# Norms, queries and the embedding moved to other places in the order of a two-layer mixer and expert kernel

## Chip, cores and metric

The kernel runs as one program on one core of a Trainium2 chip. The time is device microseconds of one launch. Before the change it took 3446.77 us, the median of three runs (3446.35 to 3449.32).

## What is computed

Two equal layers over 512 tokens of width 1024, all in float32:

```
z = x @ w_in;  mix = concat(retention, dilated attention, mLSTM of slices of z)
x1 = LayerNorm(alpha * x + mix @ w_out)
qry = x1 @ wq                                    # 8 heads, two halves of 128
sc  = qry . keys                                 # 128 keys for each half
16 best of each half, 16 best of their 256 sums -> 16 rows of 16384, gate g = softmax
y   = sum over heads and k of gelu(x1 . expert_u[row]) * g * expert_v[row]
e   = sigmoid(x1 @ ple_wg + ple_bg) * (p @ ple_wp)
x   = LayerNorm(alpha * x1 + y + e)
```

Each token reads its own 8 x 16 rows of `expert_u` and of `expert_v`, 4 KB each. That is 2048 gathers of 128 rows (512 KB) over both layers.

## The kernel before

A layer has a mixer part and an expert part. The tokens stand in four blocks of 128. In the expert part the unit is a pair n = 8 x block + head, with 16 rows k: U(n,k) and V(n,k) are the gathers of the k-th chosen row of `expert_u` and `expert_v` for the 128 tokens of the block.

Everything is written by hand: each engine has its own list of steps and waits on semaphores for the others. The order on the engines around the change:

- **GpSimd** issues all gathers in one order: U of pair 0, half of U of pair 1, V of pair 0, the rest of U of pair 1, and then U(n+1,k), V(n,k) in turn. There are eight slots for U and eight for V. U(n,k) waits until the dot product of the U row eight places earlier is done, V(n,k) until the V row eight places earlier is used.
- **VectorE** does one dot product per U row (L1077). Between them stand pieces of other work: the layer norms of blocks 2 and 3 (`LN1_AT`), the top-16 search of later pairs (`halves_step`, `pairs_step`), `weights(n-1, 1)` behind dot 1 and `weights(n, 0)` behind dot 9 (L1109), which wait for a gelu, the embedding's part (`PLE_ROW`), and in pairs 2 to 7 every fourth V row: V(n-1,8) is added behind dot 11 of pair n (L1126).
- **ScalarE** does for each pair: gelu of dots 0 to 7, eight diagonals (L622, a weight on the diagonal of a 128 x 128 matrix), gelu of dots 8 to 15, eight diagonals, the copies of queries and scores out of PSUM (L642, L657), and in even pairs the softmax of two later pairs (`choice`, L604).
- **PE** multiplies a diagonal by a V row and adds into PSUM (L1627), and does queries (L1433), scores (L1448 and L1454), the embedding (L1588 to L1592) and transposes (L1412, L1601).
- **SyncE** loads the weights of query m when query m-2 is done, into one of two buffers.

Queries are taken in two forms. ("q", (h, 0)) is head h for block 0 alone (128 tokens); ("q", (h, 1)) is head h for blocks 1 to 3 (384 tokens), done in pair h + 2 (`REST_AT`). `MIXER_STEPS` is the order of the mixer part, `pair_steps(n)` gives what pair n has on PE and ScalarE beside its V rows, and each engine walks both.

## Time and profile before

| | us |
|---|---|
| median of the runs | 3446.77 |
| profiled execution, its own time | 3447.63 |
| its span, first to last instruction | 3445.8 |
| PE busy | 2920.6 (85%) |
| VectorE busy | 2160.6 (63%) |
| GpSimd busy | 1983.9 (58%) |
| ScalarE busy | 688.7 (20%) |
| gathers' share of 16 DMA engines | 78.9% |

Busy time is summed over the whole span, in which stages with different limits stand one behind the other: the mixers from 0 to about 300 us and from 1720 to about 2020 us, the expert parts behind them. In a timeline, a number in brackets is the time for which the engine stood idle before the row, and the name behind it what ended that time. A row with a count is a merged run of instructions. In the page and its answers PE, DVE, ACT, POOL and SP are TensorE, VectorE, ScalarE, GpSimd and SyncE.

### The profile page before, as it was taken

The numbers are of one execution on the slowest core, as the hardware profiler recorded it, in microseconds if no ns is written. First come the engines' busy times: TensorE is split into PE (matmuls) and PEld (weight loads), VectorE is DVE, ScalarE is ACT, GpSimd is POOL, SyncE is SP. The second block draws the span as 40 slices with busy tenths as digits, with TensorE's granted clock in tenths as the row PEclk, the third lists the DMA queues.
The fourth block names the chain that finished last, engine by engine and source line by source line (L and its number), as shares of the span: only waits on it lengthen the run. The fifth ranks groups of instructions, "written<-read, shape, count | busy, mean of one in ns | idle before, by whom it ended". The sixth has DMA issues, their size and how long they took to land.

```text
span 3445.8 us, 26089 instructions
## 1 busy us (share of the span) xinstructions
PE 2920.6 (85%) x7696; PEld 1287.8 (37%) x7696; DVE 2160.6 (63%) x5012; ACT 688.7 (20%) x1722; POOL 1983.9 (58%) x2100
## 2 busy tenths in 40 slices
PE   8999888888778989877799998888887789798776
PEld 4555533343223323322245554333432233233222
DVE  1436777776666767775514367777766676676754
ACT  1231211111112212121112312111211122121210
POOL 0002476667776767777500135766677767677775
PEclk9999999999999999999999999999999999999999
DMA  4215999999999999999832069999999999999998
GB/s 142 75 49 186 345 407 404 405 398 408 407 409 406 406 407 400 407 409 409 336 135 73 32 212 353 406 405 405 396 409 407 410 402 408 404 403 405 409 409 333
DMA packets 360801, 1174.43 MB, mean 341 GB/s; under 512 B 36946, under 2 KB 75986, under 8 KB 360404
## 3 DMA queue, kind: packets, MB, share of 16 engines
q0 software_dynamic: 294912, 1073.87, 78.9%
q1 hardware_dynamic: 63284, 98.59, 8.2%
q8 instruction: 61, 1.00, 0.1%
q10 hardware_dynamic: 2464, 0.31, 0.1%
q14 instruction: 80, 0.66, 0.0%
HBM read 1170.54 MB, written 2.10 MB: 340 GB/s over the span
## 4 chain that ended last, share of the span: by engine, by line
PE 39%; DMA 32%; POOL 17%; issue 7%; DVE 4%; ACT 1%; DVEq 0%; ACTq 0%; SPq 0%; POOLq 0%
DMA arena<-in_peer_v,rows 22%; PE bank L1627 12%; POOL arena L569 9%; DMA arena<-in_peer_u,rows 8%; POOL arena L560 8%; PE bank L1433 5%; PE bank L1406 5%; PE yv L1406 4%; PE bank L1588 3%; PE yv L1564 2%; DVE arena L1077 2%; PE yv L1484 1%; PE bank L1564 1%; PE bank L1592 1%; DMA arena<-in_w_in 1%
## 5 line engine op out<-in xcount | busy, mean ns | idle before, releaser
L1627 PE MATMUL bank<-arena 128*128 128x512 f32 x3840 | 1867.2, 624 | 454.1 <-DMA arena<-in_peer_v,rows 436.9
L1077 DVE CUSTOM_DVE_ANT_0 arena<-arena,xps 128x1024 f32<-128x1024 f32 x1024 | 1245.9, 1219 | 757.7 <-DMA arena<-in_peer_u,rows 744.5
L1627 PEld LDWEIGHTS bank<-arena 128*128 128x128 f32 x3840 | 696.2, 194 | 1608.5 <-DMA arena<-in_peer_v,rows 811.4
L569 POOL DMA_INDIRECT arena<-in_peer_v,rows x1024 | 974.4, 952 | 470.3 <-issue 241.2
L560 POOL DMA_INDIRECT arena<-in_peer_u,rows x1024 | 972.2, 949 | 455.1 <-issue 276.6
L622 ACT ACTIVATE arena<-keep,arena 128x128 f32<-128x128 f32 x960 | 294.4, 388 | 698.7 <-DVE arena L1109 688.4
L610 ACT ACTIVATE arena<-arena 128x8 f32<-128x8 f32 x128 | 27.0, 211 | 1301.5 <-DVE arena L1077 1301.5
L1433 PE MATMUL bank<-xT,arena 128*128 128x128 f32 (+1 forms) x1024 | 227.8, 381 | 1.9 <-ACTq L762 1.5
L1406 PE MATMUL bank<-arena,xT 128*128 128x512 f32 (+1 forms) x448 | 190.1, 581 | 6.3 <-DMA arena<-in_w_in 4.2
L1433 PEld LDWEIGHTS bank<-xT,arena 128*128 128x128 f32 x1024 | 156.0, 191 | 75.7 <-issue 9.6
L1406 PE MATMUL yv<-arena,xT 128*128 128x512 f32 (+1 forms) x320 | 133.5, 572 | 0.0
L1406 PEld LDWEIGHTS bank<-arena,xT 128*128 128x128 f32 x448 | 85.9, 195 | 101.7 <-issue 92.7
L546 POOL TENSOR_TENSOR arena<-arena,normg 128x256 f32<-128x256 f32 x8 | 5.8, 724 | 191.0 <-ACTq L734 191.0
L1588 PE MATMUL bank<-arena,xT 128*128 128x512 f32 x256 | 112.5, 592 | 0.0
L1406 PEld LDWEIGHTS yv<-arena,xT 128*128 128x128 f32 x320 | 61.2, 196 | 62.9 <-issue 61.2
L1077 DVE DVE_READ_ACCUMULATOR2_ANT arena<- 128x1 f32 x1024 | 84.2, 82 | 0.0
L542 POOL MEMSET arena<- 128x3 f32 x8 | 0.4, 100 | 142.5 <-PE xps L1502 142.5
L1588 PEld LDWEIGHTS bank<-arena,xT 128*128 128x128 f32 x256 | 48.6, 190 | 61.2 <-issue 61.2
L1564 PE MATMUL yv<-arena,xT 128*128 128x512 f32 x160 | 69.6, 592 | 0.0
L537 POOL TENSOR_TENSOR arena<-arena 128x512 f32<-128x512 f32 x8 | 10.1, 1263 | 95.4 <-DVEq L1163 95.4
L1126 DVE SCALAR_TENSOR_TENSOR yv<-arena,yv 128x1024 f32<-128x1024 f32 x46 | 58.9, 1280 | 1.3
L610 ACT ACT_TABLE_LOAD x42 | 53.9, 1283 | 1.5
(288 smaller groups left out, 1908.4 us busy)
## 6 DMA issues: line engine op xcount, KB each, us to landing
arena<-in_peer_wq SPq DMA_DIRECT2D x32, 1024.0 KB, 15.4
arena<-in_w_in SPq DMA_DIRECT2D x12, 2048.0 KB, 8.1
arena<-in_peer_u,rows POOLq DMA_INDIRECT x1024, 11.2
arena<-in_peer_v,rows POOLq DMA_INDIRECT x1024, 11.2
arena<-in_w_out SPq DMA_DIRECT2D x4, 2048.0 KB, 8.1
arena<-in_ple_wg SPq DMA_DIRECT2D x4, 2048.0 KB, 20.4
arena<-in_mixer SPq DMA_DIRECT2D x2, 2112.0 KB, 19.7
ln<-in_ln SPq DMA_DIRECT2D x8, 512.0 KB, 7.8
```

The lines of the kernel that those rows point to most:

```text
L560: e.indirect_dma_start(urow[i % UR], None, a["peer_u"], bass.IndirectOffsetOnAxis(ap=rows[:, n % RR, k:k + 1], axis=0)).then_inc(u_in[i % ...
L569: e.indirect_dma_start(vrow[i % VR], None, a["peer_v"], bass.IndirectOffsetOnAxis(ap=rows[:, n % RR, k:k + 1], axis=0)).then_inc(v_in[i % ...
L610: e.activation(act_d[:, lo:hi], dots[:, n % 2, lo:hi], ACT.Gelu).then_inc(gelu_done, 1)
L622: e.activation(diag[:, k, :], ident, ACT.Copy, scale=wgt[:, n % 2, k:k + 1]).then_inc(diag_ready, 1)
L1077: e.tensor_tensor_reduce(r, r, xps[:, :], 1.0, 0.0, ALU.mult, ALU.add, dots[:, n % 2, k:k + 1]).then_inc(u_free, 1)
L1126: e.scalar_tensor_tensor(yv[:, :], vrow[i % VR], w, yv[:, :], ALU.mult, ALU.add).then_inc(v_added, 1)
L1406: ins = e.matmul(ps[:, 0:w], xT[:, k, i * P:(i + 1) * P], wt[:, k, :], start=(k == 0), stop=(k == KT - 1))
L1433: ins = e.matmul(ps[:, at:at + hi - lo], wq[m % 2][:, k, n * P:(n + 1) * P], xT[:, k, lo:hi], start=(k == 0), stop=(k == KT - 1))
L1484: ins = e.matmul(ps[:, :], wt[:, k, i * P:(i + 1) * P], xT[:, k, :], start=(k == 0), stop=(k == KT - 1))
L1564: ins = e.matmul(ps[:, :], xT[:, k, b * P:(b + 1) * P], wt[:, k % 4, side * 512:(side + 1) * 512], start=(k == 0), stop=(k == KT - 1))
L1588: e.matmul(ps[:, :], xT[:, k, b * P:(b + 1) * P], wg[:, k, :], start=(k == 0), stop=False)
L1627: ins = e.matmul(bank[m][:, :], diag[:, k, :], vrow[i % VR][:, m * 512:(m + 1) * 512], start=(h == 0 and k == 0), stop=(h == PH - 1 and k ...
```

## The change

It changes no arithmetic, only places in the order:

- The mix of block 0 is transposed and projected first. The mixes of blocks 1 and 2 are transposed behind that, mix 3 behind query 0. Projections 2 to 7 stand behind the first two scores.
- Queries and scores 4 and 5 of block 0 stand ahead of head 0's V rows (pair 0), 6 and 7 ahead of pair 1's. Before, all four stood ahead of pair 1's.
- The layer norm of block 1 moves from behind pair 0's dots to behind dot 1 of pair 1, those of blocks 2 and 3 from dots 1 and 4 of pair 1 to dots 2 and 5 of pair 2. The transposes of blocks 1 to 3 move from pair 1 to pair 2, and the square roots on ScalarE with the norms.
- The queries of blocks 1 to 3 (pairs 2 to 9) and the embedding (pairs 16 to 24) move on PE from ahead of the pair's V rows to behind V row 7, their scores behind V row 10. On ScalarE their copies stay where they were. The embedding's add on VectorE moves from behind dot 5 to behind dot 10.

The orders below come from the two programs; line numbers are those of each file (a line of the new one is some lines off from the same line of the old).

On PE, before, from the last projections on: L1564 is a projection, L1433 a query, L1448 its score, L1627 V rows (two matmuls each), L1601 the transposes of blocks 1 to 3.

```order
L1564 MATMUL bank<-arena,xT 128x512 x16
L1564 MATMUL yv<-arena,xT 128x512 x8
L1433 MATMUL bank<-xT,arena 128x128 x16
L1448 MATMUL bank<-arena 128x128 x2
L1433 MATMUL bank<-xT,arena 128x128 x16
L1448 MATMUL bank<-arena 128x128 x2
L1627 MATMUL bank<-arena 128x512 x32
```

And now (L1561, L1430, L1445, L1622 are the same things):

```order
L1561 MATMUL bank<-arena,xT 128x512 x16
L1561 MATMUL yv<-arena,xT 128x512 x8
L1430 MATMUL bank<-xT,arena 128x128 x16
L1445 MATMUL bank<-arena 128x128 x2
L1430 MATMUL bank<-xT,arena 128x128 x16
L1445 MATMUL bank<-arena 128x128 x2
L1430 MATMUL bank<-xT,arena 128x128 x16
L1445 MATMUL bank<-arena 128x128 x2
L1430 MATMUL bank<-xT,arena 128x128 x16
L1445 MATMUL bank<-arena 128x128 x2
L1622 MATMUL bank<-arena 128x512 x32
L1430 MATMUL bank<-xT,arena 128x128 x16
```

Queries and scores 4 and 5 stand ahead of the first 32 matmuls of V rows.

On PE, before, pairs 1 to 4: L1433 with 384 columns is a query of blocks 1 to 3, L1454 its score.

```order
L1448 MATMUL bank<-arena 128x128 x2
L1601 MATMUL bank<-keep,x 128x128 x24
L1627 MATMUL bank<-arena 128x512 x32
L1433 MATMUL bank<-xT,arena 128x384 x16
L1454 MATMUL bank<-arena 128x128 x6
L1627 MATMUL bank<-arena 128x512 x24
L1433 MATMUL bank<-xT,arena 128x384 x16
```

And now (L1598, L1622, L1430, L1451):

```order
L1622 MATMUL bank<-arena 128x512 x32
L1598 MATMUL bank<-keep,x 128x128 x24
L1622 MATMUL bank<-arena 128x512 x12
L1430 MATMUL bank<-xT,arena 128x384 x16
L1622 MATMUL bank<-arena 128x512 x4
L1451 MATMUL bank<-arena 128x128 x6
L1622 MATMUL bank<-arena 128x512 x20
L1430 MATMUL bank<-xT,arena 128x384 x16
L1622 MATMUL bank<-arena 128x512 x4
```

Three quarters of a pair's rows are PE's in these pairs, so 12 matmuls are the rows up to 7, and 4 are rows 9 and 10; query and score stand between them.

On ScalarE, now, pairs 2 and 3 (L623 diagonals, L643 copies of a query, L658 copies of scores, L605 choices, L611 gelu):

```order
L623 ACTIVATE arena<-keep,arena 128x128 x6
L643 COPY arena<-bank 128x384 x2
L658 COPY arena<-bank 128x3x128 x2
L605 ACT_TABLE_LOAD
L605 ACTIVATE arena<-arena 128x16 x2
L611 ACT_TABLE_LOAD
L611 ACTIVATE arena<-arena 128x8
L623 ACTIVATE arena<-keep,arena 128x128 x6
L611 ACTIVATE arena<-arena 128x8
```

This piece reads the same as before but for its line numbers: pair 2's diagonals, its copies, the choices, the gelu of pair 3's first dots, pair 3's diagonals. Nothing of it moved; what its copies wait for on PE did.

```diff
--- before.py
+++ after.py
@@ -66,7 +66,8 @@
 VHALF = (NB * PH - 1) * TOPK
 SR, RR, PC = 5, 6, D // 2
 HALF = TOPK // 2
-WEIGHT_ROW, VLAG, PLE_ROW = 1, 3, 5
+WEIGHT_ROW, VLAG, PLE_ROW = 1, 3, 10
+MID_ROW, S_ROW = 7, 10
 
 
 MIXER_STEPS = (
@@ -83,18 +84,17 @@
        ("ml_vo", 2), ("att_tp", 3), ("att_pv", 2), ("ml_s", 0), ("ml_vo", 3), ("att_pv", 3), ("ml_t", 0),
        ("ret_g", 0), ("ml_pv", 0), ("ml_pv", 1), ("ml_s", 1), ("ret_g", 1), ("ml_t", 1),
        ("ret_g", 2), ("ml_pv", 2), ("ml_pv", 3), ("ml_norm", 0), ("ret_g", 3)]
-    + [("mix_tr", b) for b in range(NB)]
-
-
-    + [("out", 0), ("out", 1), ("out", 2), ("x1_tr", 0), ("q", (0, 0)), ("s", (0, 0)), ("q", (1, 0)), ("s", (1, 0)),
-       ("out", 3), ("out", 4), ("out", 5), ("out", 6), ("out", 7),
+    + [("mix_tr", 0), ("out", 0), ("out", 1), ("mix_tr", 1), ("mix_tr", 2), ("x1_tr", 0),
+       ("q", (0, 0)), ("mix_tr", 3), ("s", (0, 0)), ("q", (1, 0)), ("s", (1, 0)),
+       ("out", 2), ("out", 3), ("out", 4), ("out", 5), ("out", 6), ("out", 7),
        ("q", (2, 0)), ("s", (2, 0)), ("q", (3, 0)), ("s", (3, 0))]
 )
 
 PAIRS = NB * PH
 SPANS = {0: (0, P), 1: (P, SEQ), 2: (0, SEQ)}
 OUT_AT = {4: 5, 9: 6, 14: 7}
-LN1_AT = {1: 2, 4: 3}
+LN1_AT = {(1, 1): 1, (2, 2): 2, (2, 5): 3}
+X1_AT = 2
 REST_AT = {n + (3 if FIRST == 6 else 2): n for n in range(FIRST)}
 PLE_AT = {16: 0, 17: 1, 18: 2, 19: 3, 21: 4, 22: 5, 23: 6, 24: 7}
 LN_AT = {26: 0, 27: 1, 28: 2}
@@ -103,9 +103,10 @@
 def pair_steps(n):
 
     steps = []
-    if n == 1:
-        for h in range(4, FIRST):
+    if n in (0, 1):
+        for h in (4 + 2 * n, 5 + 2 * n):
             steps += [("q", (h, 0)), ("s", (h, 0))]
+    if n == X1_AT:
         steps += [("x1", b) for b in range(1, NB)]
     if n in (1, 2) and FIRST + n - 1 < PH:
         steps += [("q", (FIRST + n - 1, 2)), ("s", (FIRST + n - 1, 2))]
@@ -769,9 +770,6 @@
                             choice(1)
                             gelu(0, 0)
                             gelu(0, 1)
-                        elif i == (3, 0):
-                            e.wait_ge(var_ready, 4)
-                            e.sqrt(rstd[:, 0:1], rstd[:, 0:1]).then_inc(std_ready, 1)
                         copy_q(i)
                     elif step == "s":
                         copy_s(i)
@@ -779,12 +777,10 @@
                 for n in range(PAIRS):
                     steps = pair_steps(n)
                     if n == 1:
-                        for b in range(2, NB):
-                            if b == NB - 1:
-                                copy_q((4, 0))
-                                copy_s((4, 0))
-                            e.wait_ge(var_ready, 3 + b)
-                            e.sqrt(rstd[:, 0:1], rstd[:, 0:1]).then_inc(std_ready, 1)
+                        e.wait_ge(var_ready, 4)
+                        e.sqrt(rstd[:, 0:1], rstd[:, 0:1]).then_inc(std_ready, 1)
+                    if n > 0:
+                        gelu(n, 0)
                     for step, i in steps:
                         if step == "x1":
                             for m in range(2):
@@ -792,12 +788,10 @@
                                 e.copy(xT[:, 4 * m:4 * m + 4, i * P:(i + 1) * P], src).then_inc(work_freed("x1", i, m), 1)
                             e.drain()
                             e.sem_inc(x1T_ready, 1)
-                        elif step == "q" and i[1] != 1 and i != (4, 0):
+                        elif step == "q" and i[1] != 1:
                             copy_q(i)
-                        elif step == "s" and i[1] != 1 and i != (4, 0):
+                        elif step == "s" and i[1] != 1:
                             copy_s(i)
-                    if n > 0:
-                        gelu(n, 0)
                     diagonals(n, 0)
                     if n > 0:
                         gelu(n, 1)
@@ -807,6 +801,10 @@
                         e.wait_ge(var_ready, 3 + NB + LN_AT[n])
                         e.sqrt(rstd[:, 0:1], rstd[:, 0:1]).then_inc(std_ready, 1)
                     diagonals(n, 1)
+                    if n == X1_AT - 1:
+                        for b in range(2, NB):
+                            e.wait_ge(var_ready, 3 + b)
+                            e.sqrt(rstd[:, 0:1], rstd[:, 0:1]).then_inc(std_ready, 1)
                     for step, i in steps:
                         if step == "q" and i[1] == 1:
                             copy_q(i)
@@ -1077,11 +1075,11 @@
                         e.tensor_tensor_reduce(r, r, xps[:, :], 1.0, 0.0, ALU.mult, ALU.add, dots[:, n % 2, k:k + 1]).then_inc(u_free, 1)
                         if n == 0 and k in OUT_AT:
                             add_out(OUT_AT[k])
+                        if (n, k) in LN1_AT:
+                            e.drain()
+                            first_norm(LN1_AT[n, k])
                         if n == 1:
-                            if k in LN1_AT:
-                                e.drain()
-                                first_norm(LN1_AT[k])
-                            elif k >= 8:
+                            if k >= 8:
                                 halves_step([4, 5], 2 * (k - 8), i + 1)
                                 halves_step([4, 5], 2 * (k - 8) + 1, i + 1)
                         elif n % 2 == 1 and n + 4 < PAIRS:
@@ -1366,7 +1364,6 @@
                 for n in range(PAIRS):
                     dot_products(n)
                     if n == 0:
-                        first_norm(1)
                         weights(n, 0)
                         weights(n, 1)
                         halves_first([2, 3])
@@ -1605,14 +1602,12 @@
                     for step, i in pair_steps(n):
                         if step == "x1":
                             x1_transposes(i)
-                        elif step == "q":
+                        elif step == "q" and i[1] != 1:
                             if i[1] != 0:
                                 e.wait_ge(x1T_ready, NB)
                             query(i)
-                        elif step == "s":
+                        elif step == "s" and i[1] != 1:
                             score(i)
-                        elif step == "ple":
-                            embedding(i)
                     b, h = divmod(n, PH)
                     if h == 0 and b >= 1:
                         e.wait_ge(y_added, b)
@@ -1626,6 +1621,13 @@
                         for m in range(2):
                             ins = e.matmul(bank[m][:, :], diag[:, k, :], vrow[i % VR][:, m * 512:(m + 1) * 512], start=(h == 0 and k == 0), stop=(h == PH - 1 and k == (TOPK - 2 if b == NB - 1 else TOPK - 1)))
                         ins.then_inc(v_free, 1)
+                        if k == MID_ROW and n in REST_AT:
+                            e.wait_ge(x1T_ready, NB)
+                            query((REST_AT[n], 1))
+                        elif k == S_ROW and n in REST_AT:
+                            score((REST_AT[n], 1))
+                        elif k == MID_ROW and n in PLE_AT:
+                            embedding(PLE_AT[n])
                 end_layer(e, l)
```

## Rows read from the trace of the kernel before

**Rows 1.** The page's 40 slices: GB/s that the DMA engines moved.
```profile
GB/s 142 75 49 186 345 407 404 405 398 408 407 409 406 406 407 400 407 409 409 336 135 73 32 212 353 406 405 405 396 409 407 410 402 408 404 403 405 409 409 333
```

**Rows 2.** The page's chain that ended last, by engine.
```profile
PE 39%; DMA 32%; POOL 17%; issue 7%; DVE 4%; ACT 1%; DVEq 0%; ACTq 0%; SPq 0%; POOLq 0%
```

**Rows 3.** The page's groups: the dot products on VectorE.
```profile
L1077 DVE CUSTOM_DVE_ANT_0 arena<-arena,xps 128x1024 f32<-128x1024 f32 x1024 | 1245.9, 1219 | 757.7 <-DMA arena<-in_peer_u,rows 744.5
```

**Rows 4.** Busy time by stretch: each engine's, granted PE clock, DMA share, GB/s.
```profile
380.00:430.00 50.00, 39.89 (x207) 26.57 (x205) 28.90 (x79) 11.40 (x29) 19.60 (x22) 0.93 0.86 308
549.00:593.00 44.00, 35.29 (x93) 16.46 (x92) 30.31 (x73) 9.31 (x24) 29.74 (x32) 0.96 1.03 405
...
2098.00:2148.00 50.00, 40.23 (x207) 26.65 (x206) 30.79 (x83) 13.20 (x34) 20.93 (x24) 0.93 0.89 321
```

**Rows 5.** Timeline of PE, layer 1: start, duration, engine, line, operation.
```profile
272.91 0.65 PE L1412 MATMUL bank<-keep,acc 128*128 128x128 f32 x4 [3.82 <-DVE acc L1315]
...
278.12 7.03 PE L1564 MATMUL bank<-arena,xT 128*128 128x512 f32 x16
...
298.72 1.04 PE L1412 MATMUL bank<-keep,x 128*128 128x128 f32 x8
...
344.58 3.73 PE L1433 MATMUL bank<-xT,arena 128*128 128x128 f32 x32
...
357.44 30.43 PE L1627 MATMUL bank<-arena 128*128 128x512 f32 x64 [3.02 <-ACT arena L622]
```

**Rows 6.** Timeline of GpSimd, the gathers of layer 1's first pairs.
```profile
361.50 0.94 POOL L569 DMA_INDIRECT arena<-in_peer_v,rows  x1 [2.57 <-PE bank L1627]
...
396.62 0.93 POOL L560 DMA_INDIRECT arena<-in_peer_u,rows  x1 [13.81 <-DVE arena L1077]
...
415.78 0.93 POOL L560 DMA_INDIRECT arena<-in_peer_u,rows  x1 [10.58 <-DVE arena L1077]
417.02 0.94 POOL L569 DMA_INDIRECT arena<-in_peer_v,rows  x1 [0.30 <-issue]
```

**Rows 7.** Query weights issued from 340 to 360 us (two loads).
```profile
DMA to landing us min/median/max: 17.9/22.4/27.0
```

**Rows 8.** Timeline of PE, one query, its scores and the V rows behind.
```profile
549.47 10.48 PE L1433 MATMUL bank<-xT,arena 128*128 128x384 f32 x32
560.55 1.60 PE L1454 MATMUL bank<-arena 128*128 128x128 f32 x12 [0.60 <-ACTq L643]
562.00 10.47 PE L1627 MATMUL bank<-arena 128*128 128x512 f32 x24
```

**Rows 9.** Timeline of ScalarE in the same pair: last copy, gelu's table, gelu.
```profile
562.20 0.48 ACT L657 COPY arena<-bank 128x384 f32<-128x384 f32 x1 [0.19 <-PE bank L1454]
...
564.77 1.28 ACT L610 ACT_TABLE_LOAD   x1
567.64 0.21 ACT L610 ACTIVATE arena<-arena 128x8 f32<-128x8 f32 x1 [1.58 <-DVE arena L1077]
```

**Rows 10.** Timeline of VectorE in the same pair: weights, and the added row.
```profile
575.21 0.23 DVE L1109 SCALAR_TENSOR_TENSOR arena<-arena 128x8 f32<-128x8 f32 x1
...
581.32 1.28 DVE L1126 SCALAR_TENSOR_TENSOR yv<-arena,yv 128x1024 f32<-128x1024 f32 x1
```

**Rows 11.** Timeline of GpSimd: the gathers V(3,0), V(5,0) and V(8,0).
```profile
495.32 0.95 POOL L569 DMA_INDIRECT arena<-in_peer_v,rows  x1 [4.06 <-issue]
...
582.87 0.94 POOL L569 DMA_INDIRECT arena<-in_peer_v,rows  x1 [1.65 <-DVE yv L1126]
...
718.07 0.94 POOL L569 DMA_INDIRECT arena<-in_peer_v,rows  x1 [3.17 <-DVE yv L1126]
```

**Rows 12.** V gathers from issue to landing: 415 to 425, 550 to 720, 1060 to 1300 us.
```profile
DMA to landing us min/median/max: 5.3/6.2/6.5
...
DMA to landing us min/median/max: 10.1/12.3/13.9
...
DMA to landing us min/median/max: 9.1/11.0/18.2
```

## The prediction

> **What bounds the kernel now.** I read the 40 slices first. After each of the two mixers (slices 1 to 3 and 20 to 23) the transfers run at 400 to 409 GB/s until the layer ends [rows 1]: the gathers of expert rows fill the DMA engines, and the chain that ended last names DMA and PE waiting on it [rows 2]. The group of costliest instructions says the same of VectorE: its 1024 dot products take 1219 ns each, and of the 757.7 us it idled ahead of them 744.5 were ended by the landing of a U row [rows 3]. So in the expert part of a layer only two things cost time: a moment in which the DMA engines have nothing to do, and more bytes. No bytes are added. I therefore looked at stretches: 380 to 430 us moved 308 GB/s and 2098 to 2148 us (the same place in layer 2) 321, where a pair of heads later on moves 405 [rows 4]. Those are the holes that the change can close. GpSimd issues all gathers in one order, so a hole is always a GpSimd wait long enough to outlast what is already queued; its rows show which slot it waited for.
>
> **The change part by part.** *Mixer end.* PE transposes the four mixes from 272.91 and starts the first projection at 278.12 [rows 5]. Now only block 0 is transposed ahead (1.2 us) and its copies end some 0.7 us later, so the projection starts at about 274.8, 3.4 us earlier. Behind the second projection stands the norm of block 0 as before; its transposes move from 298.72 to about 294.8, and head 0's first rows with them. But projection 2 is put behind the first two scores and one mix transpose too: six projections (6.9 us each, from 278.12 to 298.72 there are three) stand where five stood, so the queries of head 2 start at 294.8 + 12.1 + 41.2 = 348.1 instead of 344.58 [rows 5]. The dot products of head 0 take in three of these projections and end about 2.9 us later. I price the mixer end at +3 us on the V gathers; its ends are -3.4 (the early start keeps its worth) and +4.
>
> *Queries 4 and 5 ahead of head 0's V rows.* Before, V rows started at 357.44 with their weights in place [rows 5]. Now PE, and ScalarE with its copies, do queries 4 and 5 first. SyncE loads their weights only when queries 2 and 3 have left the buffer (352 and 357 us). Beside gathers such a load took 17.9 and 27.0 us to land [rows 7]; GpSimd stops issuing after eight V rows, at 361.5, so I take 17.9: query 4 starts at 370, score 5 is copied at 380, the diagonals take 2.5 more, V rows start at about 382.5, 25 us later. GpSimd's ninth V gather followed the first V row by 4.1 us (361.50 against 357.44 [rows 5, 6]): it goes at 386.6, then one per 1.7 us, then eight U rows, so U of pair 2 starts at about 410.7 and V(1,0) at 411.9. Against that, the wait in the old program on the norms of blocks 2 and 3 goes: two holes in GpSimd, 13.81 and 10.58 us [rows 6]. In the old program V(1,2) went at 417.02; in the new one it goes at 411.9 + 2 x 2.48 = 416.9. The two cancel: V(2,0) goes at about 452 in both. The loads for queries 8 and 9, which fell into the old hole, now come in the full stream (2 x 1.2 MB with the keys, at 405 GB/s 5.8 us more queue). Ends: 12 us later if a load takes 27.0, 12 us earlier if it takes 5.5, like an idle DMA. The norms of blocks 1 to 3 inside the dots of pairs 1 and 2 hold VectorE a few microseconds each; GpSimd is then 8 rows of slots (20 us) ahead, so I take them at 0.
>
> *Queries of blocks 1 to 3 behind V row 7 (pairs 2 to 9).* This is the term that decides. PE alone gains: the score waited 0.6 us for its copy, and no longer does. But ScalarE keeps its order: diagonals of pair n, copies of query and scores, choices, then the gelu of pair n+1. The copies used to end 13 us after PE had begun the pair (549.47 to 562.68 [rows 8, 9]), long before the gelu's dots were there (gelu at 567.64 [rows 9]). Now query n starts only when V(n,7) is consumed, and V(n,7) lands just behind U(n+1,7), at about 567.6: t0 = 569.4. Then: query 10.5; V rows 9 and 10, 3.5 (24 matmuls in 10.47 are six rows); score 1.6; last copy 0.5; so ScalarE is held to t0 + 16.1 = 585.5, with choices and two table loads 589. VectorE's weights after dot 9, at 575.21 before [rows 10], wait for that gelu: 13 to 14 us. Behind them in VectorE's queue stand dots 10 and 11 and the row added on VectorE (V(n,8), at 581.32 before [rows 10]). That row's slot is what GpSimd waits for before V(n+1,0): it already waited 1.65 us for it at 582.87 and 3.17 at 718.07 [rows 11]. There is no slack in that slot, so the whole hold goes through: V(5,0) at about 594 instead of 582.87. The queue then holds 12.3 us of landing [rows 12], of which 6.2 is what a gather takes with little ahead of it [rows 12]: it runs dry, and from then on each pair is a loop:
>
> - seven V and seven U gathers from V(n,0), at the 1.242 us in which GpSimd issues: 17.4
> - landing of V(n,7): 6.5 (5.3 to 6.5 [rows 12])
> - its row on PE: 1.8
> - query, two rows, score, copy: 10.5 + 3.5 + 1.6 + 0.5 = 16.1
> - gelu and weights: 0.5; choices and table loads in even pairs 3.4 (562.68 to 566.05 [rows 9]), mean 1.7
> - dots 10 and 11, 2.4; steps of the top-16 search between them 0 to 2.4 (priced as at most two more such instructions), mean 1.5; added row 1.3
>
> Sum 49.2 us per pair. Before, V(3,0) went at 495.32 and V(8,0) at 718.07 [rows 11]: five pairs, 44.6 each. First gate: t0(2) = 452 + 17.4 + 12.5 + 1.8 = 483.7, plus 16.1 + 3.9 + 4.3 = 508, 12.7 later than 495.32. Five loops add 5 x 4.6 = 23. V(8,0) is 35.7 late; the old queue was 12.3 - 6.5 = 5.8 deeper, so landings are 29.9 late. Pairs 8 and 9 have no row on VectorE; there the hold reaches GpSimd only over U slots, some 5 us against 6.5 of landing: +0.5. A layer costs 30, layer 2 has the same order and nearly the same times: +60 us.
>
> *The embedding behind V row 7 (pairs 16 to 24), its add at dot 10.* The same hold, but PE's part is nine matmuls of a projection's size (7.7 us) and no score follows: gelu at t0 + 10 to 12. The gathers there land in 11.0 us [rows 12]. The slots allow some 9 to 10 us of landing before GpSimd waits, which is over the 6.2 it needs. I take 0; if this cover fails it is 2 us a pair, 16 a layer.
>
> The profiled execution took 3447.63 us (span 3445.8 and 1.8 around it), the median of the runs is 3446.77. 3446.8 + 60 = 3507 us.
>
> **The Trainium skill against the rows.** Beside gathers a load of query weights took 17.9 and 27.0 us [rows 7]. The Trainium skill (DMA: Bandwidth & Descriptors, Queues, rings and completion order) has each DMA engine alternate packet by packet between queues that have work, which would let 1 MB through in about twice its own time, an estimate of 6 us; the trace does not agree, and by that rule V rows of head 0 would start some 12 us earlier and the total would be about 3485. A gather with little ahead of it landed in 5.3 to 6.5 us [rows 12]. The same page of the Trainium skill (Anatomy of one DMA, SWDGE path) fits 2.0 us plus the bytes at 436 GB/s, an estimate of 3.2 us for 512 KB; by that each loop is 3.3 us shorter and the total about 3474. The sum above goes by the rows.
>
> **The rivals.** *Faster:* ScalarE's hold never reaches GpSimd, and the holes close. The worth of the holes is 50 x (1 - 308/405) = 12 us and 50 x (1 - 321/405) = 10.4 us [rows 4], with 3.4 us twice for the early start: 3447 - 29 = 3418. It decides if V rows of head 0 start before about 372 us and if the V(n,8) slot has over 12 us of slack. For it: GpSimd idled 24 us in those two holes. Against it: the 1.65 and 3.17 us waits show a slot with no slack. *Absorbed:* the first hold empties the queue, but GpSimd, which also waits for PE now and then, catches up inside a pair, so that only the first gate (12.7 - 5.8 = 7 us a layer) stays: 3461. Against it: 32 gathers take GpSimd 39.7 of 44 us, so it can win back 4 of 12. *Nothing:* gain of the holes and loss at the gates cancel: within 7 us of 3447.
>
> **How the numbers follow.** Forecast (the loop in six pairs of both layers) 0.76, its own range 3483 to 3530: 1.5 us per loop either way is 15, a load of 27.0 us adds 20 at most, and landing at 5.3 takes off 12. Absorbed 0.08, nothing 0.04, faster 0.12. About 7 us (0.2%) is what a measurement of this kernel can tell from no change. Faster 0.12, same 0.04, slower 0.84. The range reaches down to the nothing case, 3448, and up to 3530, where some 7 in 100 lie above; below lie the faster case and half of the nothing case, 14.
>
> **What would show it.** In the new trace: the weights of VectorE (L1107) idle 10 us or more on the gelu in pairs 3 to 8, and in no later pair as much; the first GpSimd gather of V in these pairs waits about 10 us for the row added on VectorE; V(n+1,0) repeats every 48 to 50 us; DMA falls to about 360 GB/s between 480 and 760 us; V rows of head 0 start near 382; PE idles in the middle of the pairs and its granted clock falls there. It is wrong if those pairs still move 404 GB/s, if the gelu does not wait behind the score's copy, or if V rows of head 0 start before 372 us.

## The result, and the profile after

The changed kernel takes 3547.32 us (median of six runs, 3542.44 to 3550.52), the one before 3446.56 beside it: a ratio of 1.0291, with an interval of 1.0278 to 1.0304. It is 100.8 us slower; forecast were 60. The profiled execution took 3546.58 us with a span of 3544.8.

The page of the new kernel cuts the span in 40 slices; the GB/s moved in each:

```profile
GB/s 147 83 29 195 330 367 364 381 354 373 407 409 409 409 407 405 405 409 407 337 137 72 49 219 315 369 357 367 359 379 407 409 409 409 407 400 405 409 406 340
```

In slices 6 to 10 and 26 to 30 stand 354 to 381 GB/s where 396 to 409 stood [rows 1]; from slices 11 and 31 on the two programs read nearly alike. The loss lies in the first third of each expert part. The chain of the new kernel by engine:

```profile
PE 44%; DMA 28%; POOL 12%; DVE 7%; issue 6%; ACT 2%; DVEq 0%; ACTq 0%; SPq 0%; POOLq 0%
```

DMA has 28% where it had 32, and VectorE 7 where it had 4 [rows 2]. Of the page's groups, the dot products and VectorE's weights:

```profile
L1075 DVE CUSTOM_DVE_ANT_0 arena<-arena,xps 128x1024 f32<-128x1024 f32 x1024 | 1240.6, 1217 | 502.2 <-DMA arena<-in_peer_u,rows 478.6
...
L1107 DVE SCALAR_TENSOR_TENSOR arena<-arena 128x8 f32<-128x8 f32 x128 | 28.6, 223 | 382.1 <-ACT arena L611 379.5
```

VectorE's wait for U rows fell from 744.5 us [rows 3] to 478.6, which by itself would look like a gain. The second row shows what took its place: 379.5 us ahead of 128 small instructions, waiting for the gelu (L611). The wait for a transfer has become a wait for another engine's instruction, and all that is queued on VectorE behind it waits too.

The loop that the prediction described, in the new trace. ScalarE's last score copy and its gelu of pair 4's first dots, then VectorE's weights and the added row, then GpSimd's V(3,0), V(4,0), V(5,0) and V(8,0). V(4,0) at 565.64 is the one that this chain ends in:

```profile
558.09 0.48 ACT L658 COPY arena<-bank 128x384 f32<-128x384 f32 x1 [0.19 <-PE bank L1451]
558.68 0.21 ACT L611 ACTIVATE arena<-arena 128x8 f32<-128x8 f32 x1
```

```profile
558.92 0.23 DVE L1107 SCALAR_TENSOR_TENSOR arena<-arena 128x8 f32<-128x8 f32 x1 [12.60 <-ACT arena L611]
...
564.09 1.28 DVE L1124 SCALAR_TENSOR_TENSOR yv<-arena,yv 128x1024 f32<-128x1024 f32 x1
```

```profile
516.51 0.94 POOL L570 DMA_INDIRECT arena<-in_peer_v,rows  x1 [14.48 <-issue]
...
565.64 0.94 POOL L570 DMA_INDIRECT arena<-in_peer_v,rows  x1 [9.68 <-DVE yv L1124]
...
615.71 0.94 POOL L570 DMA_INDIRECT arena<-in_peer_v,rows  x1 [10.64 <-DVE yv L1124]
...
764.32 0.94 POOL L570 DMA_INDIRECT arena<-in_peer_v,rows  x1 [9.52 <-DVE yv L1124]
```

The gelu no longer waits for dots, as it did before [rows 9]; it follows a copy by 0.11 us. Copy, gelu, weights, dots 10 and 11 with two steps of the search, added row, gather: one chain of 7.6 us, with no gap over 0.3 us. V(3,0), V(5,0) and V(8,0) go at 516.51, 615.71 and 764.32 instead of 495.32, 582.87 and 718.07 [rows 11]. The five pairs take 247.8 us, 49.6 each, where 44.6 was and 49.2 was forecast. That the DMA engines run dry shows in the same stretch cut in 40 (490 to 700 us, 5.25 us a slice):

```profile
GB/s 411 404 408 385 82 171 300 418 410 408 410 409 407 387 167 327 387 412 412 409 408 410 395 204 230 306 419 411 407 407 410 402 386 176 309 407 407 410 410 408
```

Four holes, at about 512, 564, 611 and 663 us, one ahead of each V(n,0). Between them the slices read 386 to 419 GB/s, the low ones next to a hole and the rest from 402 up: apart from the holes this stretch is not slower. The three V gathers issued from 510 to 522 us, behind such a hole:

```profile
DMA to landing us min/median/max: 4.2/5.9/6.6
```

The first of them found nothing queued and took 4.2 us; in full flow it is 10.1 to 13.9 [rows 12]. The Trainium skill (DMA: Bandwidth & Descriptors, Anatomy of one DMA) gives 2.0 us plus the bytes at 436 GB/s for a software-made DMA, an estimate of 3.2 us for 512 KB; the trace does not agree, with 4.2 at the shortest and 5.9 in the median, nearer to the 6.2 of [rows 12].

PE at the end of the mixer and up to head 0's V rows:

```profile
275.04 8.66 PE L1561 MATMUL yv<-arena,xT 128*128 128x512 f32 x16 [0.71 <-ACTq L757]
...
296.76 1.09 PE L1409 MATMUL bank<-keep,x 128*128 128x128 f32 x4 [4.44 <-DVE xT L1316]
...
299.41 6.71 PE L1430 MATMUL bank<-xT,arena 128*128 128x128 f32 x32 [0.71 <-ACTq L763]
...
353.32 3.73 PE L1430 MATMUL bank<-xT,arena 128*128 128x128 f32 x32
...
371.52 6.50 PE L1430 MATMUL bank<-xT,arena 128*128 128x128 f32 x32 [8.37 <-DMA arena<-in_peer_wq]
...
387.57 13.01 PE L1622 MATMUL bank<-arena 128*128 128x512 f32 x26 [3.08 <-ACT arena L623]
```

The projection starts early as forecast (275.04; 274.8 was said), but it takes 8.66 us where the first took 7.03 [rows 5], PE idles 4.44 ahead of the transposes of x1, and the query behind that idle, head 0's, takes 6.71 us instead of 3.84; head 1's, a few microseconds on, takes 3.74 in both programs. Head 2's query starts at 353.32 instead of 344.58, V rows at 387.57 instead of 357.44 [rows 5]. GpSimd's two longest waits in this stretch:

```profile
335.02 0.94 POOL L561 DMA_INDIRECT arena<-in_peer_u,rows  x1 [6.72 <-DVE arena L1075]
...
391.41 0.94 POOL L570 DMA_INDIRECT arena<-in_peer_v,rows  x1 [24.93 <-PE bank L1622]
```

The two holes of before, 13.81 and 10.58 us [rows 6], are gone; in their place stands one of 24.93. By stretch, the columns of [rows 4]:

```profile
380.00:430.00 50.00, 42.14 (x170) 24.94 (x170) 32.23 (x84) 14.52 (x40) 26.72 (x29) 0.95 0.85 304
549.00:593.00 44.00, 32.48 (x80) 14.77 (x79) 31.61 (x69) 5.58 (x17) 26.09 (x29) 0.84 0.96 365
2098.00:2148.00 50.00, 35.86 (x180) 25.58 (x178) 37.70 (x103) 2.66 (x9) 21.14 (x23) 0.86 0.89 322
```

The stretches that were to be filled move 304 and 322 GB/s, as before (308, 321); the one that moved 405 moves 365, at a granted clock of 0.84 instead of 0.96.

### The profile page after: what moved, and what is told of

Its sections match the earlier page's. It is cut to its first block, busy times and chain, and to the rows that moved or that the text cites. A ratio compares the mean times of both kernels' runs of the same rounds, so it can differ in the third digit from the quotient of the medians.

```text
span 3544.8 us, 26093 instructions
## 1 busy us (share of the span) xinstructions
PE 2931.3 (83%) x7696; PEld 1304.1 (37%) x7696; DVE 2138.5 (60%) x5012; ACT 691.8 (20%) x1724; POOL 1982.0 (56%) x2100
## 4 chain that ended last, share of the span: by engine, by line
PE 44%; DMA 28%; POOL 12%; DVE 7%; issue 6%; ACT 2%; DVEq 0%; ACTq 0%; SPq 0%; POOLq 0%
DMA arena<-in_peer_v,rows 22%; PE bank L1622 16%; POOL arena L570 6%; PE bank L1430 6%; POOL arena L561 6%; PE bank L1403 5%; DMA arena<-in_peer_u,rows 4%; PE yv L1403 4%; DVE arena L1075 4%; PE bank L1585 3%; PE yv L1561 2%; PE bank L1561 2%; PE yv L1481 1%; DMA arena<-in_peer_wq 1%; PE bank L1589 1%
## 5 line engine op out<-in xcount | busy, mean ns | idle before, releaser
L1622 PE MATMUL bank<-arena 128*128 128x512 f32 x3840 | 1875.0, 626 | 523.0 <-DMA arena<-in_peer_v,rows 476.6
L1075 DVE CUSTOM_DVE_ANT_0 arena<-arena,xps 128x1024 f32<-128x1024 f32 x1024 | 1240.6, 1217 | 502.2 <-DMA arena<-in_peer_u,rows 478.6
L1622 PEld LDWEIGHTS bank<-arena 128*128 128x128 f32 x3840 | 701.7, 195 | 1672.4 <-issue 827.2
L623 ACT ACTIVATE arena<-keep,arena 128x128 f32<-128x128 f32 x960 | 294.2, 388 | 426.6 <-DVE arena L1107 415.6
L1107 DVE SCALAR_TENSOR_TENSOR arena<-arena 128x8 f32<-128x8 f32 x128 | 28.6, 223 | 382.1 <-ACT arena L611 379.5
L1430 PE MATMUL bank<-xT,arena 128*128 128x128 f32 (+1 forms) x1024 | 238.7, 396 | 22.3 <-DMA arena<-in_peer_wq 20.7
L611 ACT ACTIVATE arena<-arena 128x8 f32<-128x8 f32 x128 | 26.9, 210 | 954.0 <-DVE arena L1075 952.9
L1430 PEld LDWEIGHTS bank<-xT,arena 128*128 128x128 f32 x1024 | 166.7, 205 | 96.8 <-DMA arena<-in_peer_wq 21.4
L643 ACT COPY arena<-bank 128x384 f32<-128x384 f32 x32 | 15.3, 478 | 370.5 <-PE bank L1430 370.5
L538 POOL TENSOR_TENSOR arena<-arena 128x512 f32<-128x512 f32 x8 | 10.1, 1261 | 93.2 <-DVEq L1161 93.2
```

The costliest lines, as they stand in the source:

```text
L623: e.activation(diag[:, k, :], ident, ACT.Copy, scale=wgt[:, n % 2, k:k + 1]).then_inc(diag_ready, 1)
L1075: e.tensor_tensor_reduce(r, r, xps[:, :], 1.0, 0.0, ALU.mult, ALU.add, dots[:, n % 2, k:k + 1]).then_inc(u_free, 1)
L1107: e.scalar_tensor_tensor(wgt[:, n % 2, lo:hi], act_d[:, lo:hi], grec[:, 0:1], gexp[:, b, lo:hi], ALU.mult, ALU.mult).then_inc(wgt_ready, 1)
L1430: ins = e.matmul(ps[:, at:at + hi - lo], wq[m % 2][:, k, n * P:(n + 1) * P], xT[:, k, lo:hi], start=(k == 0), stop=(k == KT - 1))
L1622: ins = e.matmul(bank[m][:, :], diag[:, k, :], vrow[i % VR][:, m * 512:(m + 1) * 512], start=(h == 0 and k == 0), stop=(h == PH - 1 and k ...
```

## The experiments

Eleven kernels. The first four ask what holds the loop, the next three take the other parts one at a time, the last four look for what is worth keeping. Ratios are to the kernel before, run beside them, and so are differences unless another kernel is named. The edits are shown shortened: `...` stands where lines or parts of lines are left out.

### e1: the queries of blocks 1 to 3 back at the pair's start

```diff
-elif step == "q" and i[1] != 1:
+elif step == "q":
...
-if k == MID_ROW and n in REST_AT: ... query
-elif k == S_ROW and n in REST_AT: score
```

> The new order with one part undone: the queries of blocks 1 to 3 and their scores stand again ahead of the pair's V rows. Theory A (ScalarE is held by the score's copy, VectorE's weights by the gelu behind it, GpSimd by the row added on VectorE): from V(2,0) to V(11,0) the new order took 43.5 us more in layer 1 and 46 in layer 2, so about 85 us come back and some 14 stay: 3455 to 3470 us; V(n,0) every 44 to 45 us in pairs 3 to 8. Theory B (the late start of head 0's V rows empties the DMA queue, and GpSimd, only 3% faster than the DMA engines, never fills it again): the time stays above 3520 us.

Measured: 3471.62 us, 1.0074 (1.0058 to 1.0091). 75.7 of the 100.8 us go, some 10 less than theory A had put, and the time is just above its range; theory B is far off. V(5,0) waits 1.6 us for the added row, as in the old program, and V(3,0) to V(8,0) take 221.9 us. What stays, 25.7 us, belongs to the other parts.

### e2: only those queries moved, in the kernel before

```diff
-elif step == "q": ...
+elif step == "q" and i[1] != 1: ...
...
+if k == 7 and n in REST_AT: ... query((REST_AT[n], 1))
+elif k == 10 and n in REST_AT: score((REST_AT[n], 1))
```

> The kernel before with this one part added: queries of blocks 1 to 3 behind V row 7, scores behind V row 10. Theory A: 85 us slower, 3525 to 3540 us, with V(n,0) every 49 to 50 us. Theory B: the start is as before, so 3447 to 3465 us.

Measured: 3519.65 us, 1.0216 (1.0199 to 1.0233), +73.7. That is 5 us under the range of theory A; V(n,0) repeats every 49.9 us, as it said. V(3,0) goes at 503.9, 8.6 us later than before, V(8,0) at 753.4, 35.3 later. Doing it alone costs what undoing it gives back (75.7), so this part stands by itself. GpSimd's V(4,0):

```profile
554.06 0.94 POOL L569 DMA_INDIRECT arena<-in_peer_v,rows  x1 [10.77 <-DVE yv L1126]
```

### e3: the same queries in mid-pair, ScalarE's copies behind the next pair's gelu

```diff
 if n > 0:
     gelu(n, 0)
+for step, i in pair_steps(n - 1) if n > 0 else []:
+    if step == "q" and i[1] == 1: copy_q(i)
+    elif step == "s" and i[1] == 1: copy_s(i)
```

(the same copies at the end of the pair are taken out)

> The new order, PE's order untouched, but on ScalarE the copies of query and scores of pair n stand behind the gelu of pair n+1's first dots instead of ahead of it. Theory A: the hold is gone although PE does all as in the new order, 3455 to 3475 us. Theory C (PE's query in the middle of a pair holds the V slots, ScalarE's order has no part in it): 3535 us or more, V(n,0) still every 49 us.

Measured: 3472.91 us, 1.0072 (1.0056 to 1.0089), the time of e1. PE still has query and score in the middle of the pair; ScalarE alone does its work in another order. One gelu of this kernel, the first copy behind it, and GpSimd's wait of that pair:

```profile
580.48 0.21 ACT L611 ACTIVATE arena<-arena 128x8 f32<-128x8 f32 x1 [10.47 <-DVE arena L1076]
587.75 0.48 ACT L643 COPY arena<-bank 128x384 f32<-128x384 f32 x1 [7.05 <-PE bank L1431]
```

```profile
592.88 0.94 POOL L570 DMA_INDIRECT arena<-in_peer_v,rows  x1 [0.66 <-DVE yv L1125]
```

The gelu again waits for dots and runs 7 us before the copy; the wait of V(5,0), 10.64 us in the changed kernel, is 0.66. This is the cause shown by itself: not the place on PE alone, but that ScalarE's queue puts copies that now come late ahead of a gelu that is not late.

### e4: score right behind the query

```diff
 query((REST_AT[n], 1))
-elif k == S_ROW and n in REST_AT:
-    score((REST_AT[n], 1))
+score((REST_AT[n], 1))
```

> The new order, with the scores directly behind the query (behind V row 7) instead of behind V row 10. Theory A: the loop loses two V rows (3.5 us) and gains a wait of 0.6 us for the copy, 2.9 us per loop, 6 gates in each of 2 layers: 35 us faster than the new order, about 3512 us. Theory C: PE does the same work in the middle of the pair, no change, 3545 us. Theory B: no change.

Measured: 3506.76 us, 1.0174 (1.0157 to 1.0191), 40.6 less than the changed kernel. The total is near the 35 that was expected, its place is not. V(3,0) to V(8,0) takes 238.4 us in layer 1 and 238.5 in layer 2 (247.8 and 251.0 in the changed kernel): 1.9 and 2.5 us a loop, for 2.9. The five loops make 21.9 us in all; some 10 more come behind V(8,0), where the queries of pairs 8 and 9 still hold. From PE's start on the query of pair 3 to the last score copy it takes 13.2 us instead of 15.8, which is 2.6. The rest of the hold is still there, as GpSimd's V(4,0) shows:

```profile
561.61 0.94 POOL L570 DMA_INDIRECT arena<-in_peer_v,rows  x1 [7.37 <-DVE yv L1124]
```

### e5: only queries 4 and 5 ahead of head 0's V rows

```diff
-if n == 1:
-    for h in range(4, FIRST):
+if n in (0, 1):
+    for h in (4 + 2 * n, 5 + 2 * n):
         steps += [("q", (h, 0)), ("s", (h, 0))]
```

> The kernel before with one part added: queries and scores 4 and 5 of block 0 ahead of head 0's V rows. The first part of the new order costs 26 us in all (the run with the queries of blocks 1 to 3 back in place). Theory D (the wait for the weights of queries 4 and 5 holds head 0's V rows by 25 us and GpSimd with them, and that is most of the 26): 3460 to 3475 us, GpSimd waits over 20 us for the ninth V slot. Theory E (the new mixer end is most of it): 3445 to 3452 us.

Measured: 3472.38 us, 1.0076 (1.0059 to 1.0093), +25.2, as theory D had it. V(2,0) goes 11.8 us later. GpSimd in this kernel:

```profile
383.38 0.94 POOL L570 DMA_INDIRECT arena<-in_peer_v,rows  x1 [25.13 <-PE bank L1625]
...
427.60 0.93 POOL L561 DMA_INDIRECT arena<-in_peer_u,rows  x1 [15.23 <-DVE arena L1075]
```

A new hole of 25.13 us, and one of 15.23 where pair 1's holes were: 380 to 430 us move 260 GB/s.

### e6: only the new end of the mixer

```diff
-[("mix_tr", b) for b in range(NB)] ...
+[("mix_tr", 0), ("out", 0), ("out", 1), ("mix_tr", 1), ("mix_tr", 2), ("x1_tr", 0),
+ ("q", (0, 0)), ("mix_tr", 3), ("s", (0, 0)), ("q", (1, 0)), ("s", (1, 0)),
+ ("out", 2), ... ("out", 7),
```

> The kernel before with one part added: mix of block 0 transposed and projected first, projections 2 to 7 behind the first two scores. Theory E: V(0,0) goes 8 us late in each layer and the DMA engines never win that back: 3460 to 3465 us. Theory D: the delay falls into the hole at the norms of blocks 2 and 3 and is lost in it: 3446 to 3452 us.

Measured: 3463.37 us, 1.0047 (1.003 to 1.0064), +16.1, as theory E had it. PE:

```profile
275.09 8.57 PE L1562 MATMUL yv<-arena,xT 128*128 128x512 f32 x16 [0.71 <-ACTq L754]
...
296.71 1.09 PE L1410 MATMUL bank<-keep,x 128*128 128x128 f32 x4 [4.44 <-DVE xT L1316]
...
299.35 6.67 PE L1431 MATMUL bank<-xT,arena 128*128 128x128 f32 x32 [0.71 <-ACTq L760]
```

The same three rows as in the changed kernel. V(0,0) goes at 356.8 instead of 348.7, V(2,0) at 458.9 instead of 451.8: 8.1 and 7.1 us late.

### e7: only the norms and the transposes of blocks 1 to 3

```diff
-LN1_AT = {1: 2, 4: 3}
+LN1_AT = {(1, 1): 1, (2, 2): 2, (2, 5): 3}
+X1_AT = 2
```

(with the square roots and `first_norm(1)` moved as in the change. One more move belongs to it, in the change too: on ScalarE the gelu of pair 1's first dots stands ahead of the copies of queries 4 to 7 and of the transposes of blocks 1 to 3, where it stood behind them)

> The kernel before with one part added: norms of blocks 1 to 3 behind dots of pairs 1 and 2, their transposes in pair 2; queries 4 to 7 all ahead of pair 1's V rows as before. By the holes in the old trace (308 and 321 GB/s where 405 are moved) 12 and 10 us are to be had: 3424 to 3432 us. Rival: the holes are those of queries 4 to 7 on PE and only change their name, 3440 to 3450 us.

Measured: 3431.67 us, 0.9958 (0.9941 to 0.9974), 15.6 us faster than before. V(1,0) goes 13.5 us earlier, V(2,0) 10.1, V(8,0) 6.9. One hole where two were, and the stretch 380 to 430 us:

```profile
400.68 0.94 POOL L563 DMA_INDIRECT arena<-in_peer_u,rows  x1 [11.44 <-DVE arena L1077]
```

```profile
380.00:430.00 50.00, 40.10 (x192) 25.48 (x190) 36.47 (x96) 9.78 (x28) 29.29 (x31) 0.97 0.98 360
```

360 GB/s in place of 308 [rows 4] is 50 x (1 - 308/360) = 7.2 us in this layer, and the last V gather of the layer goes 6.8 us earlier.

What the two holes were is seen on VectorE in the kernel before:

```profile
393.47 0.16 DVE L869 RECIPROCAL rstd<-rstd 128x1 f32<-128x1 f32 x1 [8.99 <-ACT rstd L787]
...
413.92 0.23 DVE L1109 SCALAR_TENSOR_TENSOR arena<-arena 128x8 f32<-128x8 f32 x1 [10.99 <-ACT arena L610]
```

In the first, block 3's norm waits for its square root, which ScalarE does behind the copies of query 4. In the second, the weights wait for the gelu behind the copies of queries 5 to 7 and of the transposes: the same hold as in the loop of the changed kernel, present in the old one. In e7 this gelu runs at 385.09 instead of 413.68. By these rows part of the gain is the order on ScalarE and not the place of the norms; no kernel here takes the two apart. The rival was half right too: in the hole that is left VectorE's search waits 12.21 us for the scores of queries 4 and 5.

### e8: e3, with queries 4 to 7 ahead of pair 1's V rows

```diff
-if n in (0, 1):
-    for h in (4 + 2 * n, 5 + 2 * n):
+if n == 1:
+    for h in range(4, FIRST):
```

(on top of e3)

> The new order with the gelu ahead of the copies (3473 us) and with queries 4 to 7 all ahead of pair 1's V rows as before. Theory D: the 26 us of the first part go and the norms' gain shows, 3430 to 3445 us. Theory E: only the mixer end matters, 3465 to 3475 us.

Measured: 3449.96 us, 1.0006 (0.9997 to 1.0016), above the range of theory D. The difference to e3 is 22.9 us, which is queries 4 and 5 again (25.2 alone), from the other side. The gain of the norms does not show, since the new end of the mixer (16.1, e6) is still in this kernel; theory D had left it out.

### e9: e7 with the queries in mid-pair and the gelu ahead of their copies

```diff
+    if k == MID_ROW and n in REST_AT: ... query((REST_AT[n], 1))
+    elif k == S_ROW and n in REST_AT: score((REST_AT[n], 1))
```

(on top of e7, with ScalarE's copies as in e3)

> The old mixer end and queries 4 to 7 ahead of pair 1 as before; norms of blocks 1 to 3 moved; queries of blocks 1 to 3 behind V row 7 with the gelu ahead of their copies on ScalarE; embedding as before. Theory F (the parts add up: norms alone 0.9958 of before, query in the middle costs nothing once the gelu is ahead): 3430 to 3435 us, ratio 0.995 to 0.997. Theory G (query in the middle with the gelu ahead takes away PE's wait and V slots come free earlier, so it wins some us more): 3422 to 3428 us. Theory H (it still costs a little, the 7 us wait at V(9,0) that stands in the run with the gelu first): 3436 to 3442 us.

Measured: 3434.29 us, 0.9963 (0.995 to 0.9976). This is theory F. With ScalarE in the right order the place of these queries on PE is worth nothing, neither way, within what this measures.

### e10: e7 with a third end of the mixer

```diff
+("mix_tr", 0), ("out", 0), ("mix_tr", 1), ("out", 1), ("out", 2), ("x1_tr", 0),
+("q", (0, 0)), ("mix_tr", 2), ("s", (0, 0)), ("q", (1, 0)), ("s", (1, 0)),
+("out", 3), ("out", 4), ("mix_tr", 3), ("out", 5), ("out", 6), ("out", 7),
```

> The run with the norms alone, and a third mixer end: mix 0 transposed and projected first, but mix 1 and projection 2 fill the time in which block 0 is normed, and mix 2 and 3 come later. Theory I (the 16 us of the new mixer end come from PE's 4.4 us idle, the slow clock behind it and projection 2 behind the scores, not from mix 0 going first): as the norms alone or up to 6 us better, 3426 to 3433 us. Theory J (any order with mix 0 first costs, since projections 5 to 7 or the copies come late): 3440 us or more.

Measured: 3441.49 us, 0.9986 (0.9977 to 0.9994), 9.8 us more than e7, as theory J had it. On PE the first projection, head 0's query, and projections 5 and 6:

```profile
274.05 9.65 PE L1561 MATMUL yv<-arena,xT 128*128 128x512 f32 x16 [0.71 <-ACTq L757]
...
299.95 3.84 PE L1430 MATMUL bank<-xT,arena 128*128 128x128 f32 x32 [0.76 <-ACTq L763]
...
326.16 13.97 PE L1561 MATMUL bank<-arena,xT 128*128 128x512 f32 x32 [1.60 <-DVE x L1130]
```

The idle of 4.44 us and the slow query are gone (3.84 us). Still nothing is won, so the idle and the slow query are not all of the 16 us. The projection that starts 4 us earlier takes 9.65 us instead of 7.03, x1's transposes start at 298.15 us instead of 298.72, and a wait of 1.60 us on VectorE comes in ahead of projection 5. Layer 1 ends 3.2 us later than in e7, layer 2 adds 9.2. In layer 2, 2.4 of these stand ahead of x1's transposes, and 5.0 come between these and head 2's query, where two mix transposes take 2 us, that wait 2.08, and projections 5 and 6 15.67 us instead of 13.90.

Why the early start is worth little is seen in the granted clock, the last but two of the numbers in such a row. The kernel before:

```profile
270.00:274.00 4.00, 1.09 (x10) 1.10 (x11) 3.93 (x8) 0.00 (x0) 2.43 (x2) 1.00 0.96 310
274.00:278.00 4.00, 4.00 (x23) 4.00 (x22) 1.95 (x4) 1.75 (x3) 0.00 (x0) 0.57 1.00 358
278.00:282.00 4.00, 4.00 (x13) 1.85 (x12) 0.57 (x1) 1.87 (x2) 0.00 (x0) 1.00 1.08 349
```

And e10:

```profile
274.00:278.00 4.00, 3.95 (x5) 1.85 (x6) 0.00 (x0) 0.00 (x0) 0.00 (x0) 0.50 1.02 345
278.00:282.00 4.00, 4.00 (x9) 1.65 (x8) 0.00 (x0) 0.00 (x0) 0.00 (x0) 0.86 1.05 338
```

Behind PE's idle of 3.8 us the clock is at its lower level (0.50 is 1.2 GHz, 1.00 is 2.4) until about 278 us in the kernel before, and about 279 in e10. The old order spent that time on four mix transposes, work of 5 us all told; the new one spends it on a projection, whose first part then runs at half speed, and does the transposes later. The Trainium skill (TensorE: Matmul & The Clock Gate, Part 1) states that work that begins behind an idle starts at the lower clock. The trace agrees in part: the clock is low behind the idle, but the row of 270 to 274 us still has 1.00, though the transposes began at 272.91. By that rule part of the 3.4 us of early start would have been taken off beforehand; 1.45 us were kept in the changed kernel, whose first projection ended at 283.70 instead of 285.15.

### e11: e7 with the embedding behind V row 7

```diff
-WEIGHT_ROW, VLAG, PLE_ROW = 1, 3, 5
+WEIGHT_ROW, VLAG, PLE_ROW = 1, 3, 10
+    if k == MID_ROW and n in PLE_AT: embedding(PLE_AT[n])
```

> The run with the norms alone, and the embedding behind V row 7 with its add behind dot 10. Priced at nothing: 3430 to 3434 us, though GpSimd waits 8.5 us at V(17,0) and V(22,0). Rival: those waits empty the queue, 2 us a pair, 32 us in all: 3460 us.

Measured: 3431.52 us, 0.9959 (0.9947 to 0.997), e7's ratio. This part costs nothing that these runs can tell. e7 and e11 are both faster than the kernel before, by 15.6 and 14.3 us, 0.4%.

## Why the prediction was wrong in size and right in direction

**The parts, measured apart.** Over both layers: queries of blocks 1 to 3 +73.7 (e2), queries 4 and 5 +25.2 (e5), end of the mixer +16.1 (e6), norms -15.6 (e7), embedding 0 (e11 has e7's ratio). The sum is +99.4, the change measured +100.8: in the total the parts hardly touch each other. Without the first, the others make 25.7, and e1 measured 25.7 too.

**Right: what decides and how.** Score's copy, gelu, weights, added row, V(n+1,0): each link is a row above, e3 removes the loss by taking one link out, and e4 shows that the time of the score goes into the hold. V(3,0) to V(8,0) took 247.8 us in layer 1 against 246.0 forecast, and 251.0 in layer 2. One sign failed: the wait on the gelu was to be shorter in all pairs behind the eighth, and it is 17.17 us in pair 9, the longest of layer 1. The absorbed case fell with this: GpSimd caught up nothing inside a pair. The faster case had named its own condition, that the slot of V(n,8) has over 12 us to spare, and it had none.

**Wrong: "The two cancel: V(2,0) goes at about 452 in both".** In the new kernel it went at 458.0, 6.2 us late, and single edits say why. For V(2,0) in layer 1 the end of the mixer makes +7.1 (e6), queries 4 and 5 +11.8 (e5), the norms -10.1 (e7); here the parts sum to 8.8, so they overlap by 2.6. The term that was mis-sized is the first, priced at +3 with ends of -3.4 and +4: the measured 7.1 lies outside both. The sum took each piece of PE's work at the duration that it had in the old order, behind work without a gap. In the new one the first projection runs partly at the lower clock (8.66 against 7.03 us). Behind projection 1 PE has 1.9 us of mix transposes to do, where it had all of projection 2, while VectorE norms block 0; then VectorE copies mix 1 out of the bank that x1's transposes need:

```profile
294.54 1.28 DVE L870 SCALAR_TENSOR_TENSOR x<-x,rstd,ln 128x1024 f32<-128x1024 f32 x1
295.92 0.69 DVE L1316 COPY xT<-bank 128x512 f32<-128x512 f32 x1
```

So x1's transposes wait 4.44 us and start at 296.76, where 294.8 was said, and head 0's query behind them meets the lower clock again: from x1's transposes to projection 2 it takes 15.4 us for 12.1. These two, 2.0 and 3.3, are what head 2's query is late against the 348.1 of the sum. The changed kernel from 296 to 313 us, where 1.00 stood before:

```profile
296.00:300.00 4.00, 2.53 (x11) 2.16 (x11) 1.30 (x2) 1.74 (x4) 0.00 (x0) 0.50 0.02 4
300.00:313.00 13.00, 12.44 (x82) 11.77 (x82) 5.08 (x24) 2.82 (x8) 0.00 (x0) 0.79 0.33 100
```

So an order that adds no instructions pays in their speed. e6 alone has the same rows and the 16.1 us. That the idle of 4.44 us is what pulls the clock down there is read from the trace; e10, which is without that idle, has this query at 3.84 us. How the 16.1 us divide is not shown: e10, without idle and slow query, still loses 9.8. Queries 4 and 5 came out near their price: their load took 14.4 us to land, less than the 17.9 taken, but could start only at 357.1, 5 us later than said, since query 2 was late; V rows of head 0 began 5 us behind the 382.5 of the sum. The rule of the Trainium skill (DMA: Bandwidth & Descriptors, Queues, rings and completion order) by which the prediction estimated 6 us for this load fails here too: 14.4 is over twice that. What the sum took as a full return is the two holes, 24.4 us. They gave 10.1 at V(2,0) and 6.9 at V(8,0): e7 still waits 11.44 us in one of them, for VectorE. The sum put both down to the norms, but the second was a wait for the gelu (e7).

**Wrong: the credit of 5.8 us for the deeper queue, and the 0.5 for pairs 8 and 9.** In layer 1 the new program was 46.2 us late at V(8,0) (764.3 against 718.1), 42.0 at V(9,0) (804.0 against 762.0), 49.7 at V(11,0) (893.9 against 844.2) and 47.5 at the last V gather. So 4.2 us of credit did come, and 7.7 went again behind the holds of pairs 8 and 9. VectorE's weights in pair 9 and GpSimd's next wait:

```profile
812.33 0.23 DVE L1107 SCALAR_TENSOR_TENSOR arena<-arena 128x8 f32<-128x8 f32 x1 [17.17 <-ACT arena L611]
```

```profile
814.19 0.94 POOL L561 DMA_INDIRECT arena<-in_peer_u,rows  x1 [6.73 <-DVE arena L1075]
```

No row is added on VectorE there, but its dots are, and U slots come free only with them: 17.17 us are more than eight slots cover. The prediction had let 5 us of a hold of 13 reach GpSimd, against 6.5 of landing; the hold was 17, and GpSimd waited 6.73.

**Added up.** Four steps of the sum, in us by which the new kernel is later:

| | forecast | layer 1 | layer 2 |
|---|---|---|---|
| up to V(2,0) | 0 | +6.2 | +6.9 |
| first gate, V(3,0) | +12.7 | +15.0 | +15.8 |
| five loops, to V(8,0) | +23 | +25.0 | +28.0 |
| behind V(8,0) | -5.3 | +1.3 | +0.8 |
| sum | 30.4 | 47.5 | 51.5 |

Of the 38 us between 60.8 and 99.0, 13 are the start of pair 2 and 13 what follows V(8,0), 5 the first gate and 7 the loops. (The first gate took 12.5 and 4.3 where the rows and the loop have 12.3 and 5.2, which is 0.7 too little.)

**The embedding at 0** was right: GpSimd waits 8.5 us ahead of V(17,0) and 8.7 ahead of V(22,0) in the changed kernel, and its lag at V(17,0), V(22,0) and the last V gather is 48.2, 47.8 and 47.5 us. The old kernel has waits of 7.9 and 8.1 us at V(16,8) and V(21,8). In e11, with the embedding moved, no cost is measured.

## What to carry to other kernels

Where several engines walk one list of steps, moving a step on one of them moves what waits for it on all: ask of each in-order queue what stands behind the step's consumer, and move the consumer too (e3: one reorder on ScalarE was worth 74 us). Look for the same hold in the kernel that you start from: here it stood in pair 1 (e7). Price work that is put behind an idle at the clock that the rows show there, not at the duration it had in an unbroken run. Try the parts of a change one by one: here one of five gained 15.6 us, and three others cost 115.

## What the hardware showed that I had not expected

- The first projection began at 275.09, 275.04 and 274.05 us in three kernels, took 8.57, 8.66 and 9.65 (e6, the changed kernel, e10), and ended at 283.66, 283.70 and 283.70. Among these three an earlier start was used up entirely by the lower clock.
- Between the holes the slices of 5.25 us read 386 to 419 GB/s, most of them over 404: the DMA engines run at full pace within one or two slices of a hole.
- The first V gather behind a hole, with nothing queued, took 4.2 us to land; the next two took 5.9 and 6.6.
